# A hybrid decoder trunk on eight cores: one 512-column group in the MLP piece of four tiles, a table for more taps, reordered sample work, a later w_out load, and identity products in group 0

### Which function is being tuned?

```python
h = rmsnorm(x, norm1_g)
u, v, za, zg, zb, zc, zx = split(h @ w_in)            # 2304 columns
ya = gelu(u) * (tril(ws) @ layernorm(gelu(v)) + bias)  # 128-row chunks, 8 heads
glu = za * sigmoid(zg)
yb = silu(layernorm(causal_conv31(glu)))               # 31 taps per channel
cx = zc * zx
yc = zb * causal_conv3(cx)
x = x + concat(ya, yb, yc) @ w_out
x = x + square(relu(rmsnorm(x, norm2_g) @ w_ff1)) @ w_ff2   # w_ff1: 1024 x 4096
# after layer 2: y = rmsnorm(x, norm_f_g)
# further outputs: the last 30 rows of glu and the last 2 of cx, of prompt and samples,
# and the samples' layernorm(gelu(v))
```

### What does the change do?

- The piece of four tiles gets one group of four tiles (512 columns) in f1, in place of two groups of two (256 columns). Two intermediate buffers of 512 columns take the place of three of 384 there. The first f2 tile of each group waits for each hidden slice by itself.
- The table that says how many taps are done by a step holds for groups up to 5 (it was 2).
- TensorE multiplies the bfloat16 identity by itself at seven places of group 0 and ahead of it, 12 to 56 times each; nobody reads the results. The bfloat16 identity is made earlier.
- w_out of layer 2 is loaded in group 9 after the rest of w_in (it was at the end of group 8).
- For the samples: the two transposes of the prompt's states use different columns of a bank, with no wait between; the transposes of the samples' states come behind the step's MLP units; the v output is worked out and stored later.

```diff
 def groups1(k):
     n = NTF[k]
-    return [(0, n)] if n <= 2 else [(0, (n + 1) // 2), ((n + 1) // 2, n // 2)]
+    return [(0, n)] if n in (2, 4) else [(0, (n + 1) // 2), ((n + 1) // 2, n // 2)]
+def rl_depth(k):
+    return (2, 512) if NTF[k] == 4 else (3, 384)
+def square_of(k, b, t, c):
+    j = 0 if t < groups1(k)[0][1] else 1
+    return [x for x in range(n1u(k)) if unit1(k, b, x)[1:] == (j, c)][0] + 1
...
             # TensorE, prompt_states
-                pe.wait_ge(S.a_sp8, 2 * l + 1)
                 for c in range(2):
-                    ins = pe.transpose(ps[4][0:2, c * 128:(c + 1) * 128], CX[:, c, 256:258], ident[:])
+                    ins = pe.transpose(ps[4][0:2, 256 + c * 128:384 + c * 128], CX[:, c, 256:258], ident[:])
...
             # TensorE, f2
-                pe.wait_ge(S.a_f, b1(k) + b * n1u(k) + squares_for(k, b, t))
+                first = half == 0 and t in [t0 for t0, _ in groups1(k)]
+                if not first:
+                    pe.wait_ge(S.a_f, b1(k) + b * n1u(k) + squares_for(k, b, t))
...
                 for c in range(8):
+                    if first:
+                        pe.wait_ge(S.a_f, b1(k) + b * n1u(k) + square_of(k, b, t, c))
                     ins = pe.matmul(...)
...
+            def busy(b, n):
+                for _ in range(n):
+                    pe.matmul(ps[b][:, 0:128], lhsT=ident_bf[:], rhs=ident_bf[:], start=True, stop=True)
             pe.wait_ge(S.consts, 4)
+            busy(2, 56)
             pe.wait_ge(S.cst, 16 * 7)
...
             n1(0)
+            busy(2, 12)
             a1(0)
+            busy(2, 20)
             a2(0)
...
                 units(units_at(m, "B"))
+                if m == 0:
+                    pe.wait_ge(S.a_sel, 4)
+                    busy(1, 28)
                 if m + 1 < NM:
                     n1(m + 1)
+                if m == 0:
+                    busy(1, 12)
...
                 units(units_at(m, "C1"))
+                if m == 0:
+                    busy(1, 40)
                 c2(m)
+                if m == 0:
+                    busy(0, 12)
                 units(units_at(m, "C2"))
                 wo(m)
+                units(units_at(m, "D"))
                 if isamp(m):
                     states(m)
-                units(units_at(m, "D"))
...
             # VectorE; vout(m), the v output of the samples, was the end of vnorm(m) and now
             # runs after the units of step A1
-                if m is not None and m < 3:
+                if m is not None and m < 6:
                     some_taps(m, max(0, TAPS[pos] + 62 * m - taps[0]))
...
             # GpSimd: step A9
                 next_win(m, (S.p_b, 9), 6)
+                if m == 9:
+                    pool.wait_ge(S.p_wo, 2 * TI(m))
+                    load_wout(1)
...
                 units(units_at(m, "C2"))
-                if m == 8:
-                    pool.wait_ge(S.p_wo, 2 * TI(m + 1))
-                    load_wout(1)
```

More of the change, by code:

```diff
@@ L336, in build_nc @@
         ps = [es.enter_context(nc.psum_tensor("ps%d" % i, [128, 512], F32)) for i in range(8)]
-        rl = [rlt[:, i * 384:(i + 1) * 384] for i in range(3)]
         junk = rlt[:, 0:D]
@@ L401, in bank_wo, with rl @@
             return i if m == 0 else 4 + i
+        def rl(k, u):
+            n, w = rl_depth(k)
+            return rlt[:, u % n * w:(u % n + 1) * w]
         def xmix(m, tt):
@@ L686, in sync_engine @@
                     load_gb(1, 1)
-                for pos in ("N2", "A5", "A6", "A7", "A8"):
+                for pos in ("N2", "A5", "A6", "A7", "A8", "A9", "B", "N1", "A1"):
                     units(units_at(m, pos))
@@ L691, in sync_engine @@
                     sp.dma_start(out=vs_o[ly(m), :, :], in_=gv[:, 1, :]).then_inc(S.ovs, 16)
-                for pos in ("A9", "B", "N1", "A1", "A2"):
-                    units(units_at(m, pos))
+                units(units_at(m, "A2"))
                 if m == 0:
@@ L1192, in prompt_states @@
                 act.wait_ge(S.p_nt, NC(qn1(min(m + 1, NM - 1)) + 1))
-                act.wait_ge(S.p_sp8, 2 * l + 1)
+                act.wait_ge(S.p_sp8, 2 * l + 2)
                 act.activation(out=xnf[0:30, 0:256], in_=ps[4][0:30, 0:256], func=AF.Copy, scale=0.5).then_inc(S.a_sp8, 1)
-                act.wait_ge(S.p_sp8, 2 * l + 2)
-                act.activation(out=xnf[0:2, 256:512], in_=ps[4][0:2, 0:256], func=AF.Copy).then_inc(S.a_sp8, 1)
+                act.activation(out=xnf[0:2, 256:512], in_=ps[4][0:2, 256:512], func=AF.Copy).then_inc(S.a_sp8, 1)
             def states(m):
-                n = NSS * ly(m)
                 act.wait_ge(S.p_yb, 2 * (m + 1))
@@ L1207, in states, with states_out @@
                     act.activation(out=q3([tcp, th][c][:, 480:512]), in_=CXS[:, c, :, 8:10], func=AF.Copy).then_inc(S.a_sc, 1)
+            def states_out(m):
+                n = NSS * ly(m)
                 for s4 in range(4):
@@ L1230, in f1 @@
                 if u >= 3:
-                    act.wait_ge(S.a_f, u - 2)
+                    act.wait_ge(S.a_f, max(u - rl_depth(k)[0] + 1, b1(k)))
                 if b == 0 and i < 3 and finals(k, 0) > 0:
                     act.wait_ge(S.a_zs, finals(k, 0))
-                act.activation(out=rl[u % 3][:, :n], in_=ps[u % 2][:, :n], func=AF.Relu).then_inc(S.a_rl, 1)
+                act.activation(out=rl(k, u)[:, :n], in_=ps[u % 2][:, :n], func=AF.Relu).then_inc(S.a_rl, 1)
                 if i > 0:
@@ L1248, in square @@
                 act.wait_ge(S.a_rl, u + 1)
-                act.activation(out=aT[:, hc, t0 * 128:(t0 + n_t) * 128], in_=rl[u % 3][:, :128 * n_t], func=AF.Square).then_inc(S.a_f, 1)
+                act.activation(out=aT[:, hc, t0 * 128:(t0 + n_t) * 128], in_=rl(k, u)[:, :128 * n_t], func=AF.Square).then_inc(S.a_f, 1)
             def final_sq(k, t):
@@ L1315, in scalar_engine @@
                 units(units_at(m, "D"))
+                if isamp(m):
+                    states_out(m)
                 n2s(m)
@@ L1456, in vnorm, with vout @@
                                       op0=ALU.subtract, op1=ALU.mult).then_inc(S.d_vn, 1)
[L1457 to L1466, removed]
+            def vout(m):
+                l = ly(m)
+                x = XM[m % 2][:, 1, :]
+                dve.tensor_scalar(out=gv[:, 1, :], in0=gv[:, 0, :], scalar1=vst[:, 0, 6:7], scalar2=vst[:, 0, 9:10],
+                                  op0=ALU.subtract, op1=ALU.mult).then_inc(S.d_vo, 1)
+                dve.wait_ge(S.lnl, 32 * (l + 1))
+                dve.wait_ge(S.d_vo, 3 * l + 1)
+                dve.tensor_tensor(out=gv[:, 1, :], in0=gv[:, 1, :], in1=x[:, 0:512], op=ALU.mult).then_inc(S.d_vo, 1)
+                dve.wait_ge(S.d_vo, 3 * l + 2)
+                dve.tensor_tensor(out=gv[:, 1, :], in0=gv[:, 1, :], in1=x[:, 512:1024], op=ALU.add).then_inc(S.d_vo, 1)
             def yc(m):
@@ L1660, in vector_engine @@
                 ya(m, 1)
-                for pos in ("A1", "A2"):
-                    units(units_at(m, pos), m)
-                    even(m, pos)
+                units(units_at(m, "A1"), m)
+                even(m, "A1")
+                if isamp(m):
+                    vout(m)
+                units(units_at(m, "A2"), m)
+                even(m, "A2")
                 units(units_at(m, "K"), m)
@@ L1769, in gpsimd_engine @@
                                channel_multiplier=1).then_inc(S.consts, 1)
-            norm(qn1(0), 2)
             pool.wait_ge(S.consts, 3)
             pool.tensor_copy(out=ident_bf[:], in_=ident[:]).then_inc(S.consts, 1)
+            norm(qn1(0), 2)
             load_win(0, (2, 3, 4, 5, 6))
```

### Where does the old version spend its time?

The page is one execution under the profiler, slowest core; times in us unless marked ns, Lnnn a source line. Parts: engine busy times, 40 slices in busy tenths (PEclk is TensorE's granted clock), DMA queues, the critical chain, the costliest instruction groups (busy, mean ns, idle before and its releaser), DMA issues.

```text
span 1549.6 us, 29684 instructions; the slowest of 8 cores (1529.2 to 1549.6 us)
## 1 busy us (share of the span) xinstructions
PE 1459.0 (94%) x9434; PEld 885.9 (57%) x9434; DVE 981.5 (63%) x2124; ACT 633.3 (41%) x1316; POOL 287.6 (19%) x432
## 2 busy tenths in 40 slices
PE   5688989999999999799999999999998999989997
PEld 4455656567665655456656665656555555545554
DVE  3885768688784754656778675767666764643213
ACT  2232425345443533434435434425336244444343
POOL 5212211121111122211211111111112111112111
PEclk9677889999999999999999999999999999999999
DMA  9978889966797679999755598555567665579982
GB/s 170 187 125 124 165 138 222 174 95 135 126 223 131 124 107 164 172 215 227 146 92 127 103 213 177 114 82 124 82 150 194 119 124 83 105 149 213 141 128 77
DMA packets 168345, 223.33 MB, mean 144 GB/s; under 512 B 7070, under 2 KB 141442, under 8 KB 168194
## 3 DMA queue, kind: packets, MB, share of 16 engines
q0 software_dynamic: 135232, 131.09, 58.7%
q1 hardware_dynamic: 32962, 90.34, 18.2%
HBM read 309.68 MB, written 42.80 MB: 227 GB/s over the span
## 4 chain that ended last, share of the span: by engine, by line
PE 79%; DVE 7%; issue 6%; DMA 4%; ACT 2%; POOL 1%; DVEq 0%; ACTq 0%; POOLq 0%; SPq 0%
PE ps L1016 28%; PE ps L1001 26%; PE ps L727 11%; PE ps L930 8%; PE ps L781 3%; DMA Win<-w_in 2%; DVE acc L1349 2%; PE ps L836 1%; DVE xn L1362 1%; DMA hd<-uv 1%; DVE XF L1557 1%; PE ps L914 1%; DMA XM<-xin 0%; DVE th L1445 0%; ACT rlt L1259 0%
## 5 line engine op out<-in xcount | busy, mean ns | idle before, releaser
L1001 PE MATMUL ps<-h2T,W 128*128 128x384 bf16 (+1 forms) x3328 | 511.0, 309 | 6.8 <-ACT rlt L1234 6.7
L1016 PE MATMUL ps<-W,aT 128*128 128x512 bf16 x2176 | 498.7, 384 | 7.1 <-DVE XF L1557 5.8
L1001 PEld LDWEIGHTS ps<-h2T,W 128*128 128x128 bf16 x3328 | 325.1, 99 | 162.0 <-issue 15.8
L1349 DVE SCALAR_TENSOR_TENSOR acc<-G,cA,acc 128x256 f32<-128x256 f32 x960 | 402.6, 479 | 0.3
L1557 DVE TENSOR_TENSOR XF<-ps,XF 128x512 f32<-128x512 f32 x272 | 187.7, 690 | 289.6 <-PE ps L1016 289.0
L1016 PEld LDWEIGHTS ps<-W,aT 128*128 128x128 bf16 x2176 | 212.4, 99 | 251.7 <-issue 29.6
L1234 ACT ACTIVATE rlt<-ps 128x384 bf16<-128x384 f32 (+1 forms) x416 | 187.0, 450 | 367.1 <-PE ps L1001 365.2
L1717 POOL DMA_DIRECT2D W<-w_ff x224 | 171.0, 766 | 793.0 <-PE ps L1016 434.4
L727 PE MATMUL ps<-hT,Win 128*128 128x256 bf16 (+1 forms) x2016 | 239.3, 275 | 9.3 <-DMA Win<-w_in 4.6
L727 PEld LDWEIGHTS ps<-hT,Win 128*128 128x128 bf16 x2016 | 193.3, 100 | 53.1 <-issue 14.7
L1249 ACT ACTIVATE aT<-rlt 128x384 bf16<-128x384 bf16 (+1 forms) x416 | 194.8, 475 | 0.0
(11 more groups left out here) (125 smaller groups left out, 730.3 us busy)
## 6 DMA issues: line engine op xcount, KB each, us to landing
W<-w_ff POOLq DMA_DIRECT2D x224, 512.0 KB, 8.9
XF<-xm SPq DMA_DIRECT2D x32, 512.0 KB, 12.4
xm<-XM SPq DMA_DIRECT2D x15, 1024.0 KB, 4.5
xf<-XF SPq DMA_DIRECT2D x17, 512.0 KB, 8.9
y<-XF SPq DMA_DIRECT2D x17, 512.0 KB, 2.7
XM<-xin SPq DMA_DIRECT2D x8, 1024.0 KB, 9.7
XM<-xf SPq DMA_DIRECT2D x8, 1024.0 KB, 9.0
hd<-uv SPq DMA_DIRECT2D x11, 512.0 KB, 8.4
```

The lines of the kernel that those rows point to most:

```text
L1001: ins = pe.matmul(ps[u % 2][:, 0:n], lhsT=W[uh][:, c, hc % 4 * 128:(hc % 4 + 1) * 128], rhs=h2T[:, t0:t0 + n_t, c, :], start=(c == 0), sto ...
L1016: ins = pe.matmul(ps[2 + u % 2][:], lhsT=aT[:, c, t * 128:(t + 1) * 128], rhs=W[2 + half][:, c, :], start=(c == 0), stop=(c == 7))
L1349: ins = dve.scalar_tensor_tensor(out=dst, in0=src, scalar=bcw(l, k, c), in1=dst, op0=ALU.mult, op1=ALU.add)
```

### How long did it take before?

| | |
|---|---|
| time before, median of 3 | 1551.69 us |
| the profiled execution's own time | 1551.22 us |
| span of its slowest core (core 3) | 1549.6 us |
| spans of the eight cores | 1529.2 to 1549.6 us |
| mean granted clock of TensorE, core 3 / all cores | 0.964 / 0.964 to 0.984 |
| TensorE busy | 1459.0 us, 94% |
| VectorE / ScalarE / GpSimd busy | 63% / 41% / 19% |
| share of TensorE in the chain that ended last | 79% |

### What was expected?

The prediction took TensorE to bound the kernel, busy for 1459.0 of 1549.6 us, with time coming only from its idle gaps or clock. Terms 4 + 2 + 6 = 12 us off 1551.7 gave 1539 us, range 1518 to 1551.

### What happened to the run time?

Run time stayed within half a per cent, down by 0.28%.

The changed kernel took 1546.26 us (median of 22 executions), the kernel before 1551.69 us. The ratio of the two is 0.9972, with a 95% interval of 0.9960 to 0.9983: 0.28% faster, about 4 us, where 12.7 us were forecast.

The account below looks back on a forecast made before the run.

Parts of the forecast that it names:

- the 2: Groups 3 to 6: 512-column group spreads MLP work more evenly and, with taps by table, shortens mixer chain waits; 2 us.
- the 4 of the identity products: Group 0: identity products fill TensorE's gaps and lift the clock dips to 0.81, saving about 4 us from 53 us on.
- the 6 of the samples: Samples' state transposes: two waits, 3.7 and 2.7 us, go as MLP units come first or the wait is dropped; 6 us.
- The 512-column group saves nothing by itself on TensorE: MLP products at full clock: 32 of 256 columns take 3.66 us, 16 of 512 take 3.62; no saving.
- The stretch at 0.81 persists: TensorE's clock, 0.81 at 160 to 180 us: persists though TensorE hardly pauses; an earlier end is not counted.
- a faster end: More than 2% faster needs the 0.81 stretch to vanish, about 20 us more: 1520 us; chance 0.14.
- Moving the w_out load gives nothing: Load of w_out: no wait on it is listed, so moving the load gives nothing.
- Slower if the identity products overran their gaps and the low clock lasted longer: Products in order ahead of the chain overrun its gaps, low clock lasts some 40 us longer: 1560 us; slower 0.03.

### Why was the prediction right and wrong?

The kernel gained 0.28% (0.17 to 0.40%), about 4 us, where 12.7 us were forecast. **The main cause of the gain is the samples' part:** with the samples' states transposed ahead of the MLP units again (and the two smaller pieces of that part put back) the kernel took 1554.0 us, ratio to before 1.0066 in place of 0.9972, and the stretches that answer to it are 1.4 us longer in group 17 and 5.2 us longer behind it. **The main cause of the shortfall is the 512-column group with its longer table of taps:** with both put back the kernel took 1534.9 us, ratio 0.9936, and groups 3 to 6 took 277.9 us in place of 284.1. In the terms of the forecast, 4 + 2 + 6 us, the 2 came out as a loss of 6.2, the 4 of the identity products as nothing in the changed kernel, and the 6 of the samples as 6.2 in these stretches; the time moved by 12 us with the samples' part put back, and the rest of that is not accounted for.

- *The 512-column group saves nothing by itself on TensorE.* Right: in the changed kernel 16 products of 512 columns take 3.61 us, as 32 of 256 did (3.66 us). From the timeline of TensorE, core 6 (start, duration, line, operation, count, and the wait ahead of it):

```profile
239.22 3.61 PE L1014 MATMUL ps<-h2T,W 128*128 128x512 bf16 x16 [0.35 <-DMA h2T<-hd]
```

- *With the taps by table it spreads the work better and shortens the mixer's waits in groups 3 to 6 by 2 us.* Wrong, and the step that failed the forecast most: it lengthened them, and the stretch with them, by 6.2 us. Each f1 unit carries three of VectorE's taps, and there are half as many units, so with the 512-column group but without the longer table the transposes of acc, the sum of the taps, wait up to 12.2 us (303 us for the stretch). With the table, taps stand on VectorE ahead of the norms (in group 3 eleven taps and yc, the gated short convolution, where six taps stood), and TensorE's wait for the norm's output xn grows from 4.4 us to 7.0 on core 5; with the table alone, in two groups of 256, it is 7.6 us on core 0 and the stretch 281.6 us. I took evenness of TensorE's work for shortness of the chain, and did not ask which VectorE instructions then stand in front of the chain's.
- *The identity products lift the dips of the clock in group 0 and save 4 us.* The clock did rise, and above the 0.81 forecast (0.62 to 0.74 before, 0.86 to 0.91 after, at 60 to 80 us); the saving is wrong. On one chip the changed kernel and the one without the products took the same (medians 1541.18 and 1541.02 us, undisturbed means 1540.4 and 1540.3), and the products alone on the kernel before gave 2.3 us (undisturbed means 1544.6 and 1542.3). I worked out 2 us in 20 as if TensorE's speed were the pace of group 0. The row that I used had VectorE busy for 19.24 of 20 us, and it still is with the products: on core 2, from the transposes of acc to the next ones in the chain, it is 5.33 us without the products and 5.35 with them, as TensorE waits there for VectorE.
- *The stretch at 0.81 persists.* The forecast took the low clock at 160 to 180 us for a property of the kernel and made its vanishing the way to a faster end. It was two cores of one execution: core 1 had 1.00 in the same 20 us. The Trainium skill, page "TensorE: Matmul & The Clock Gate", section "Seeing it yourself", tells of a limiter that takes a whole die to 13/16 (81.2%) and holds it while the load lasts; the level agrees with the traces' 0.81, but in this execution only two of a die's four cores had it, and it ended (at 210 and 212 us in the kernel before) with TensorE still at work.
- *The two waits of the samples go, 6 us.* The right mechanism; the size is right by luck. The waits went (3.7 and 2.7 us over both layers, and none is left). At the end of the kernel, behind layer 2's samples, the part is worth 6.2 us (group 17 and behind it), but an estimated 3.4 us of this is TensorE's clock, which had fallen twice behind the small transposes and their pauses. In layer 1 group 8 became 4 us shorter, and group 9 gave it back, with 4.2 to 6.9 us of waiting for w_out.
- *Moving the w_out load gives nothing.* Wrong in the way it was argued, "no wait on w_out is listed": a load that nobody waited for held up those behind it. With only this load put back the kernel took 1554.05 us, ratio 1.0051, since TensorE then waits 6.7 to 17.5 us for the w_ff blocks queued behind it. In the kernel before, with the load at the same place, that wait was 4.1 us at most. Why it is so much longer beside the rest of the change stays open.
- *Slower if the identity products overran their gaps and the low clock lasted longer.* It did not come so: with and without them the changed kernel took the same.

The medians of the stretches add up to about 1 us of gain, the ratio to 4 us. The rest is to be sought in groups 0 to 2 and 8 to 9, which differ by 3 to 17 us between the cores of one execution, so that the slowest core is not the sum of the medians; which part of the change it belongs to is open.

### What carries over to other kernels?

Filler products raised TensorE's clock here (from 0.65 to 0.86 at 60 to 80 us), but a stretch that another engine paces does not get shorter by it: look at the busiest engine of that stretch first. When units become coarser, ask what else was dealt out by the unit (here the taps on VectorE), and read in that engine's order what now stands ahead of the chain. Where weight loads follow one another closely, judge the place of a load by what is queued behind it, and not by the wait for it alone; time won just ahead of such a stretch can be given back in it, as the 4 us of group 8 were in group 9.

### What did the runs show of the hardware?

- The same short waits can cost clock on one core and none on another. Ten small transposes with 2.1 to 2.5 us of waits among them stand near the end of the kernel before and of the changed kernel with its samples' part put back. On 14 of these 16 cores the granted clock fell twice behind them (stretches of 10 us at 0.83), on one once and on one not at all; from group 17's output projection to the end it took 172.7 us without a fall, 173.9 with one and 175.6 to 176.8 with two. With 0.8 us of waits and MLP products right ahead of them no core of the changed kernel fell, and it took 171.0 us in the median.
- A pair of cores can stand at a granted clock of 0.81 for some 160 us and then be at 1.00 again, with TensorE at work throughout (cores 2 and 3 from 727 to 889 us in one execution, cores 0 and 1 from 730 to 891 us in another). Where TensorE is the pace, that cost some 25 us (groups 10 and 11 took 175 us in place of 149); in groups 0 to 2 of the kernel before, some 10 us (222.2 and 225.5 us, where the other six cores had 212.6 in the median).
